# The first of four passes of a hybrid decoder step, rebuilt: load order, folded pooling weight, interleaved norms, other engine for the small sums

### What does this kernel compute?

```python
h = rmsnorm(x)
u, gb, gc, v = split(h @ w_in)                 # 512 channels each
d = trailing_mean(u, windows 2/4/8/16) - u     # group A, four groups of 128 channels
a = einsum('btgc,gcd->btgd', d, w_pool) * pool_scale
b = gb * dwconv3(gc * v)                       # group B, causal
x = x + concat(a, b) @ w_out
h = rmsnorm(x)
val, gate = split(dwconv3(h @ w_up) + bias)    # 2 x 2816 channels
x = x + (silu(gate) * val) @ w_down
y = rmsnorm(x)
```

### Which lines change?

The loads of x come first on their queue, and the weight slots 1 to 3 wait for blocks of x. The column pairs of `w_in` have a new order. `w_pool` times the pooling scale is multiplied into the pooling rows of `w_out` once, in the first pass (`fold`), so that the differences of the means go to stage 2 as they are. In the first pass the first two pairs are multiplied in halves of 256 tokens, between the norms. Norms are objects of two steps (scale, transpose), called apart; stage 2's residual norms, the 84 rows' stage 2 and the start of stage 3 are interleaved (stage 3's first pair in 384 and 128 tokens). The 84 rows' window sums, and two small steps of stage 3, go to GpSimd; the convolution's first tap goes from ScalarE to VectorE. The order of stages 2 and 4 in later passes changes slightly.

```diff
-S1_PAIRS_G = ((("gc", 0), ("v", 0)), (("gb", 0), ("gc", 1)), (("u", 3), ("u", 2)), (("v", 1), ("gb", 1)),
-              (("gc", 2), ("v", 2)), (("u", 1), ("u", 0)), (("gb", 2), ("gc", 3)), (("v", 3), ("gb", 3)))
+S1_PAIRS_G = ((("gc", 0), ("u", 3)), (("v", 0), ("u", 2)), (("gb", 0), ("gc", 1)), (("v", 1), ("u", 1)),
+              (("gb", 1), ("gc", 2)), (("v", 2), ("gc", 3)), (("gb", 2), ("v", 3)), (("gb", 3), ("u", 0)))
...
+        load_x1(0, 0)
         P.op("sp", lambda e: e.dma_start(out=cst_sb[:], in_=cst[:, :]), writes=["cst"], dsem="D_cst")
-        for i in range(4):
+        for i in range(1, 4):
...
+        RES_AFTER = {3: (0, 1), 5: (2,), 7: (3,), 11: (4, 5, 6, 7), 14: (8,), 17: (9,), 20: (10,), 23: (11,),
+                     26: (12,), 28: (13,), 29: (14,)}
+        W_AFTER_X = {1: 2, 2: 3, 3: 3}
...
+                    reads=[("x1", W_AFTER_X[i])] if i in W_AFTER_X else [], writes=[("W", slot)] + extra, dsem=f"D_w{slot}")
...
+            def scale():
+                norm_recip(n, nrows)
+                P.op("dve", lambda e: e.tensor_scalar(out=hbv, in0=src, scalar1=rs_all[0:nrows, n:n + 1], scalar2=None,
+                                                      op0=ALU.mult),
+                     reads=list(srckeys) + [("rs", n)], writes=[hk])
+
+            def turn():
...
+            return Steps(scale, turn)
...
+            hold = []
+            head = {}
+            if small:
+                for pi in range(2):
+                    head[pi] = (next_weights(), [galloc(), galloc()])
+                for c0, mid in ((0, mids[0]), (256, mids[1])):
+                    for pi in range(2):
+                        slot, gg = head[pi]
+                        for half in range(2):
+                            mm_feat(slot, half, hT, [("hT", c0 // 128), ("hT", c0 // 128 + 1)], 256,
+                                    G[gg[half]][:, c0:c0 + 256], gg[half], c0=c0)
+                    mid()
...
+                    fold(2 * pi - 8)
+                    fold(2 * pi - 7)
...
-                    P.op("dve", f, reads=[("Um", b), ("UsH", b), ("UsN", b), "smscr"], writes=["smscr"])
+                    P.op("pool", f, reads=[("Um", b), ("UsH", b), ("UsN", b), ("smscr", b)], writes=[("smscr", b)])
...
-                    P.op("pe", lambda e: e.matmul(so, lhsT=w_pool_sb[:, j, :], rhs=Dsm[j][:, :], start=True, stop=True),
-                         reads=[("Dsm", j), "wpool"], writes=[gk(g2), gt(g2)])
-                    P.op("act", lambda e: e.activation(out=aTs[:, j, :], in_=so, func=AF.Copy, scale=cc(C_PS + j)),
-                         reads=[gk(g2), "cst"], writes=[("aTs", j), gt(g2)])
...
-                P.op("pe", lambda e: e.matmul(G[g2][:, :], lhsT=w_pool_sb[:, j, :], rhs=db[:, :], start=True, stop=True),
-                     reads=[("D", j), "wpool"], writes=[gk(g2), gt(g2), "arS1_pe"])
-                P.op("act", lambda e: e.activation(out=aT[:, j, :], in_=G[g2][:, :], func=AF.Copy, scale=cc(C_PS + j)),
-                     reads=[gk(g2), "cst"], writes=[("aT", j, i) for i in range(4)] + [gt(g2)])
...
+                    out=aT[:, j, :], in0=cur[:, 15:527], scalar=1.0 / W, in1=u[:, 15:527], op0=ALU.mult, op1=ALU.subtract),
...
-            P.op("act", lambda e: e.activation(out=t, in_=cv[:, 0:512], func=AF.Copy, scale=cc(C_CW + 3 * j)),
+            P.op("dve", lambda e: e.tensor_scalar(out=t, in0=cv[:, 0:512], scalar1=cc(C_CW + 3 * j), scalar2=None,
+                                                  op0=ALU.mult),
...
+        def load_wpool():
+            P.op("sp", lambda e: e.dma_start(out=wp_f32, in_=w_pool[:, :]), writes=[("actT", 0, i) for i in range(4)]
+                 + [("actT", 1, i) for i in range(4)], dsem="D_wpool")
+
+        def scale_wpool():
+            for g in range(4):
+                P.op("act", lambda e, g=g: e.activation(out=w_pool_sb[:, g, :], in_=wp_f32[:, g * 128:(g + 1) * 128],
+                                                        func=AF.Copy, scale=cc(C_PS + g)),
+                     reads=[("actT", 0, 0), "cst"], writes=[("wpool", g)])
+
+        def fold(g):
+            gab = (galloc(), galloc())
+            for h in range(2):
+                P.op("pe", lambda e, h=h: e.matmul(G[gab[h]][:, :], lhsT=w_pool_sb[:, g, :],
+                                                   rhs=w_out_sb[:, g, h * 512:(h + 1) * 512], start=True, stop=True),
+                     reads=[("wpool", g), ("wo", g)], writes=[gk(gab[h]), gt(gab[h])])
+            P.op("act", lambda e: e.activation(out=w_out_sb[:, g, 0:512], in_=G[gab[0]][:, :], func=AF.Copy),
+                 reads=[gk(gab[0])], writes=[("wo", g), gt(gab[0])])
+            P.op("act", lambda e: e.activation(out=w_out_sb[:, g, 512:1024], in_=G[gab[1]][:, :], func=AF.Copy),
+                 reads=[gk(gab[1])], writes=[("wo", g), gt(gab[1])])
+            gdone(gab[0])
+            gdone(gab[1])
...
+            ks = S2_KORDER[:5]
+            mm_part(lambda k: aTs[:, k, 0:NSM], lambda k: ("aTs", k), NSM, w_out_sb, WOUT_KEYS, ks, True, False, ga, gb)
+            mid()
+            ks = S2_KORDER[5:]
+            mm_part(lambda k: aTs[:, k, 0:NSM], lambda k: ("aTs", k), NSM, w_out_sb, WOUT_KEYS, ks, False, True, ga, gb)
+            return ga, gb
...
+                if small and j == 0:
+                    for half in range(2):
+                        mm_feat(slot, half, aT, [("aT", k, i) for k in range(8) for i in range(3)], 384,
+                                G[gs[half]][:, 0:384], gs[half])
+                    hook(0)
+                    for half in range(2):
+                        mm_feat(slot, half, aT, [("aT", k, 3) for k in range(8)], 128,
+                                G[gs[half]][:, 384:512], gs[half], c0=384)
+                    slot0, rest0 = slot, post(0, gs, None)
+                    nslot = next_weights()
+                    continue
...
-                P.op("act", lambda e, h=h, c=c: e.activation(out=t[:, h], in_=x[:, h, :, 0:4], func=AF.Identity,
-                                                             scale=cc(C_FW + 3 * c), bias=cc(C_FB + c)),
+                P.op("pool", lambda e, h=h, c=c: e.tensor_scalar(out=t[:, h], in0=x[:, h, :, 0:4],
+                                                                 scalar1=cc(C_FW + 3 * c), scalar2=cc(C_FB + c),
+                                                                 op0=ALU.mult, op1=ALU.add),
...
+            s4_mm(3, ALLK[0:8], True, False, gab)
+            n2[3].step()
+            n2[2].step()
+            s4_mm(3, ALLK[8:16], False, False, gab)
+            n2[3].step()
+            s4_mm(3, ALLK[16:NFF], False, True, gab)
...
+        pump(1)
...
+        nb = [norm1_block(0, 0), norm1_block(0, 1)]
+        nb[0].step()
+        nb[1].step()
+        nb[0].step()
+        nb.append(norm1_block(0, 2))
+        nb[2].step()
+        nb[1].step()
+        nb.append(norm1_block(0, 3))
+        nb[3].step()
+        pbx = []
+
+        def mid0():
+            nb[2]()
+            nb[3]()
+            pbx.append(norm_transpose(xs_sb[0:NSM, :], NSM, ["xs"], hs, "hs", hTs, 0, C_G1, ["hTs"]))
+            pbx[0].step()
...
+        for k in S2_KORDER:
+            s2_mm(0, [k], k == S2_KORDER[0], k == S2_KORDER[-1], gab)
+        n2.append(s2_post(0, 0, gab))
+        for i in range(1, 4):
+            n2.append(s2_block(0, i))
+            n2[i - 1].step()
+            if i == 1:
+                for fn in after:
+                    fn()
             if i >= 2:
-                n2.pop(0)()
-        sm2 = s2_small()
+                n2[i - 2].step()
+        load_gfin()
+        gab_s = s2_small_mm(n2[2].step)
...
+                n2[3]()
+                n2.append(s2_small_post(*gab_s))
+            elif j == 1:
+                n2[4]()
```

More of the change, by code:

```diff
@@ L280, in build_nc @@
         GC = [carve(512)]
-        Dbuf = [carve(256).bitcast(BF16) for _ in range(4)]
         CV = [carve(514) for _ in range(2)]
         TT = [carve(512) for _ in range(2)]
-        assert off == ARENA
+        assert off <= ARENA
         NT1P = 5
@@ L371, in mk_consts @@
                 e.memset(Xcv[i][:, 0, 0:2], 0.0)
-            for i in range(4):
-                e.memset(Dsm[i][:, NMETA:SOFF], 0.0)
+            e.memset(aTs[:, :, NMETA:SOFF], 0.0)
             for i in range(2):
@@ L398, in build_nc @@
             plan.append(("w", wi))
[L399 to L406, removed]
+            plan += [("r", r) for r in RES_AFTER.get(wi, ())]
         assert [i for k, i in plan if k == "r"] == list(range(len(resident)))
@@ L485, in build_nc @@
         hfree = [0, 1, 2]
+        HKI = {("hb", i): i for i in range(3)}
         def next_hb(keep=True):
@@ L521, in build_nc, with stage1 @@
         S1_PAIRS = S1_PAIRS_G
-        def stage1(s):
+        POST_RANK = {("u", False): 0, ("u", True): 0, ("gb", True): 1, ("v", True): 2, ("gc", True): 3, ("gc", False): 1,
+                     ("gb", False): 2}
```

(127 more changed lines are left out.)

302 lines of the change are left out of this document (134 added, 168 removed).

### Where does the old version spend its time?

One profiled execution on the slowest core, in us unless ns is written; L12 is line 12 of the kernel. 1 busy time (PEld: TensorE's weight loads), 2 busy tenths in 40 slices (PEclk: granted clock), 3 DMA queues, 4 the chain that ended last, 5 costly groups with the idle time before them and its releaser, 6 DMA issues.

```text
span 780.4 us, 12763 instructions; the slowest of 8 cores (772.3 to 780.4 us)
## 1 busy us (share of the span) xinstructions
PE 692.4 (89%) x3760; PEld 330.6 (42%) x3760; DVE 501.1 (64%) x878; ACT 365.4 (47%) x850; POOL 194.2 (25%) x359
## 2 busy tenths in 40 slices
PE   1658839888888999999998998999998999999896
PEld 1524325444433455444443444444443444444342
DVE  2465466998867445677867546778766247888523
ACT  2223237877753422376653422566633223766312
POOL 2123002565531100044441000244430000543200
PEclk9989979999999999999999999999999999999998
DMA  8599516899999874299998621599997122980002
GB/s 184 112 155 220 101 29 136 125 169 171 168 203 181 172 177 112 46 210 169 171 152 134 129 109 54 94 170 171 149 148 135 64 99 21 173 134 1 4 16 92
DMA packets 27750, 98.68 MB, mean 126 GB/s; under 512 B 3470, under 2 KB 3982, under 8 KB 27682
## 3 DMA queue, kind: packets, MB, share of 16 engines
q0 software_dynamic: 19584, 70.92, 56.9%
q1 hardware_dynamic: 8098, 26.95, 10.3%
HBM read 158.75 MB, written 10.01 MB: 216 GB/s over the span
## 4 chain that ended last, share of the span: by engine, by line
PE 63%; DVE 13%; DMA 8%; issue 7%; ACT 7%; POOL 0%; DVEq 0%; SPq 0%; ACTq 0%; POOLq 0%
PE G L516 41%; PE G L760 9%; PE G L761 9%; DMA wslot<-w_str 5%; ACT hbuf L449 3%; DMA sm_arena<-xsm 3%; DVE arena L651 2%; DVE aT L476 1%; DVE arena L860 1%; DVE x1b L745 1%; DVE x1b L746 1%; PE TR L472 1%; PE G L738 1%; PE G L737 1%; ACT rs_all L451 1%
## 5 line engine op out<-in xcount | busy, mean ns | idle before, releaser
L834 ACT ACTIVATE arena<-G,cst_sb 128x512 f32<-128x512 f32 x176 | 134.6, 774 | 81.4 <-PE G L516 81.2
L516 PE MATMUL G<-aT,wslot 128*128 128x512 bf16 x736 | 165.0, 381 | 2.4 <-ACT Esave L867 2.2
L851 DVE SCALAR_TENSOR_TENSOR arena<-G,cst_sb,arena 128x512 f32<-128x512 f32 x176 | 124.0, 747 | 47.3 <-ACT Esave L867 34.2
L516 PE MATMUL G<-aT,sm_arena 128*128 128x512 bf16 x672 | 146.3, 379 | 0.0
L760 PE MATMUL G<-w_down_sb,actT 128*128 128x512 bf16 x352 | 134.4, 382 | 3.1 <-POOL actT L871 3.1
L761 PE MATMUL G<-w_down_sb,actT 128*128 128x512 bf16 x352 | 134.4, 382 | 0.0
L860 DVE SCALAR_TENSOR_TENSOR arena<-G,cst_sb,arena 128x512 f32<-128x512 f32 x176 | 125.4, 744 | 4.6
L871 POOL TENSOR_TENSOR actT<-arena 128x512 bf16<-128x512 f32 x88 | 95.5, 1085 | 72.3 <-ACT arena L869 50.3
L516 PEld LDWEIGHTS G<-aT,wslot 128*128 128x128 bf16 x736 | 70.9, 98 | 85.7 <-issue 5.8
L516 PE MATMUL G<-hT,wslot 128*128 128x512 bf16 (+1 forms) x432 | 91.0, 371 | 17.5 <-ACT arena L711 7.0
L516 PEld LDWEIGHTS G<-aT,sm_arena 128*128 128x128 bf16 x672 | 65.7, 98 | 79.3
(11 more groups left out here) (111 smaller groups left out, 660.3 us busy)
## 6 DMA issues: line engine op xcount, KB each, us to landing
wslot<-w_str POOLq DMA_DIRECT2D x70, 512.0 KB, 10.6
sm_arena<-w_str POOLq DMA_DIRECT2D x50, 512.0 KB, 8.4
x1b<-xp SPq DMA_DIRECT2D x13, 512.0 KB, 6.0
yp<-x1b SPq DMA_DIRECT2D x13, 512.0 KB, 2.7
xrot<-xp SPq DMA_DIRECT2D x12, 512.0 KB, 10.1
w_down_sb<-w_down POOLq DMA_DIRECT2D x11, 512.0 KB, 14.0
w_out_sb<-w_out POOLq DMA_DIRECT2D x4, 512.0 KB, 14.2
sm_arena<-xp SPq DMA_DIRECT2D x3, 512.0 KB, 3.2
```

The costliest lines, as they stand in the source:

```text
L516: ins = e.matmul(out_ap, lhsT=wslot[slot][:, k, half * 128:(half + 1) * 128], rhs=rhsT[:, k, c0:c0 + ncols], start=(k == 0), stop=(k == nk ...
L834: P.op("act", lambda e, tp=tp, g=g, c=c, h=h: e.activation(out=tp[:, h, 2:514], in_=G[g][:, :], func=AF.Identity, scale=cc(C_FW + 3 * c), ...
L851: P.op("dve", lambda e, tp=tp, g=g, c=c, h=h: e.scalar_tensor_tensor(out=tp[:, h, 1:513], in0=G[g][:, :], scalar=cc(C_FW + 3 * c + 1), in1 ...
```

### How long did it take before?

| | |
|---|---|
| time, median of 3 | 781.21 us (780.71 to 782.46) |
| profiled execution | 782.01 us, span of the slowest core 780.4 us |
| spans of the cores | 772.3 to 780.4 us, granted clock 0.975 to 0.985 |
| TensorE (PE) busy | 692.4 us (89%) |
| VectorE (DVE), ScalarE (ACT), GpSimd (POOL) busy | 501.1, 365.4, 194.2 us |
| DMA moved | 98.68 MB, mean 126 GB/s |
| chain that ended last | PE 63%, DVE 13%, DMA 8%, issue 7%, ACT 7% |

### What did the forecast say?

The prediction took TensorE to bound the kernel, idle mainly in the first pass. Its terms, 10.5 + 6.5 + 14 + 2 - 4, summed to 29 us of gain, for 752 us, range 738 to 769.

### What happened to the run time?

Faster: a run takes 3.7% less time than it did.

The changed kernel takes 753.23 us (749.45 to 755.30), against 781.84 us for the kernel before in the same comparison: a ratio of 0.963, 95% interval 0.9589 to 0.9671, 28.6 us faster. The predicted time was 752 us. All times are medians over executions in which neither half of the chip showed a lower granted clock; the other executions, 2 to 16% longer, are left out.

What follows compares the result with a forecast made beforehand.

Steps and rivals of the forecast that it cites:

- The start of stage 1: First pass: stage 1 starts on half the tokens at 17 us instead of 27.67, a gain of 10.5 us.
- earlier on TensorE is earlier at the end: First pass: all before stage 3 lies ahead of TensorE's other work, so its earlier start moves the end by nearly as much.
- Stage 1: First pass: stage 1 takes 43 us with the fold instead of 49.5, VectorE nearly binding; a gain of 6.5 us.
- Stage 2: First pass: stage 2 takes 25 us instead of 39, norm chains running under decode rows and stage 3's first 384 tokens; gain 14.
- The loads' give-back: First pass: the earlier start removes idle time in which weight loads ran ahead; 4 us given back.
- The later passes: Passes after the first: pooling matmuls and their evacuations fall away, a gain of about 2 us.
- hardly stands idle: After the first pass: TensorE, which bounds the kernel, was said to have hardly any idle time.
- The strongest way to the other side: Stages 1 and 3: GpSimd's sums delay weight loads, 30 pairs late by 1.2 us each, ending at 788 us; slower 0.04.

### Why was the prediction right in its sum and wrong in its terms?

**The measured cause.** The kernel became 28.6 us faster (781.84 to 753.23 us) because TensorE lost idle time: 12 us up to the start of the second pass, and 16 us in the passes after it. The largest single part is the fold: w_pool is multiplied into w_out once, so that no pooling matmul waits for VectorE's window sums any more. With the pooling matmuls put back the changed kernel took 764.3 us, 11.1 more, and with this fold alone the kernel before took 775.5 us, 5.4 less (it paid there for the fold itself in the second pass). The next is the interleaving of norm steps: with the norms put back in their old places the kernel took 759.7 us, 6.5 more, nearly all of it after the first pass.

**The sum.** The prediction was 752 us, five terms: stage 1 of the first pass starts earlier (10.5 us), stage 1 is shorter (6.5), stage 2 is shorter (14), the later passes lose the pooling matmuls (2), and weight loads take back 4; 29 us of gain, and 753.23 us came. By how much earlier each stage began (medians of the eight cores) the terms came as 8.2 - 5.9 + 19.6 + 16.6 - 9.9 = 28.6 us: errors of up to 15 us that cancelled. That the sum fits is luck.

**The start of stage 1** was to come 10.5 us earlier, and came 8.2 us earlier (27.1 to 18.9). The start itself came nearly as forecast, but the step "earlier on TensorE is earlier at the end" failed. With the old start put back stage 1 began 10.5 us later, and the time rose by 1.4 us only, to 754.6 us. The lead was lost in the first two column pairs: they took 17.8 us with the early start and 10.0 with the old one, so that the third pair began 2.7 us earlier and not 10.5. The early start has only half the tokens; the other half waits for its norms, as the old start did.

**Stage 1** was to shrink from 49.5 to 43 us, and grew from 49.9 to 55.4. The fault was to set its length from busy time, 33 us of matmuls and VectorE's 13 of 20 us, with each pair at its full pace of 4.07 us. The first two pairs, 8 us of that sum, took 17.8: on the slowest core their pieces wait for the second weight slot (1.26 us) and for a norm (2.13 us), and the first 32 matmuls on 256 columns start 0.22 us apart, which is the pace that 512 columns have later, although the profile gives a granted clock of 1.00 there. The fold is 3.2 us more: without it the stage took 52.2 us. Two later waits of 3.91 and 2.84 us for VectorE, after each of which 16 matmuls took 5.0 to 5.3 us in place of 3.6, are also missing from the busy times, but they are there with the old start too (3.62 and 3.59 us), so they are not what the early start costs.

**Stage 2** was to shrink by 14 us, and shrank by 18.8 (39.0 to 20.2). The reason given, the norm chains under other matmuls, is most of it: with the norms put back the stage took 33.3 us. But their work went into stage 3, which then took 100.5 us in place of 112.9. Stages 2 and 3 of the first pass together took 142.8 us before, 133.1 after, and 133.9 with the norms put back, so the interleaving gained less than 1 us there. The prediction had counted a boundary that moved as time won.

**The loads' give-back** was set at 4 us, because after an earlier start the weight loads have less idle time to run ahead in, and stage 3 of the first pass grew by 9.5 (103.4 to 112.9). The runs lay this growth to the norms and not to the loads. The norm work that moved in is 12.4 us (100.5 with the norms put back), and the new places of w_down's loads take about 3 off (115.7 with the old places in the changed kernel, 99.8 with the new ones in the kernel before). With seven of these loads left out the stage took 108.0 us, but the kernel before had to make them there as well. No run shows a give-back through the earlier start: with the old start put back the stage took 112.7 us.

**The later passes** were to give 2 us, and gave 16.6. This is the step that failed by most. The 2 us are about the pooling matmuls' own time, 12 of 0.2 us, and leave out the waits in TensorE's order: stage 1 of the third pass was 31.60 us with 28.55 busy before, and is 27.63 us with all of it busy now. That TensorE "hardly stands idle" after the first pass was wrong by the trace of the kernel before: it was busy 531.62 of 558.20 us from the second pass on, a share of 95% in which 26.6 us of idle time don't show. In the third pass 3 us of them are in stage 1, and about as much is around the norms in stage 2 (28.9 us before, 25.5 after).

**The strongest way to the other side** was that GpSimd, which issues the weight loads in order, issues them late because the window sums of the 84 extra rows, which it took over, stand ahead of them. With these sums and the two small steps of stage 3 put back on VectorE and ScalarE the kernel took 753.3 us, the same. GpSimd does issue two loads of stage 1 late (core 5: at 51.61 and 57.28 us, behind its sums, for slots whose last matmuls had ended at 44.61 and 48.68), but TensorE waited for neither: the move costs and gives nothing that can be measured in the kernel's time.

**What stays open.** Of the first pass's 12 us, the new places of w_down's loads explain 2 to 3 (put on the kernel before alone they gave 2.1 us of time, and pass 2 began 2.8 us earlier; with the old places the changed kernel began pass 2 2.0 us later and ended at the same time), and start, norms and small sums undone together 4. The fold explains none: without it pass 2 began 1.6 us earlier. If these parts add up, some 7 us are left by difference for the column order, the earlier release of accumulator banks and the convolution's first tap on VectorE, which no run undoes.

### What carries over to other kernels?

A small matmul that waits for a slower engine's chain costs TensorE its place in the order, not its 0.2 us: where a fixed weight can be multiplied into the next one, do it once, and count the waits it ends in each pass. A busy share of 95% can hide more than the change you are pricing. When a stage begins earlier or gets shorter, follow the lead to the next fixed points before calling it gain (here 10.5 us at the first pair had become 2.7 at the third, and 21.9 us at stage 3 had become 12.0 at the second pass); work that crosses a stage's boundary isn't saved. And undo parts both alone and together: three parts (the start, the norms, the small sums) that moved the second pass by at most 1 us each moved it by 4 as one.

### What did the runs show of the hardware that was not expected?

A window sum of 128 x 288 f32 took 0.45 us on VectorE before, and takes 1.12 us on GpSimd after; those of 256 columns 0.42 and 0.61. The Trainium skill, GPSIMD Engine Reference, section 4.1 Engine selection, advises against GpSimd for two-input elementwise work and puts it at about twice as slow; here it is 1.5 to 2.5 times, and the time of the kernel doesn't show it. First the two sums on VectorE before (core 5), then GpSimd's groups of them after (count, busy us, mean ns, idle before), all in stage 1 of the first pass:

```profile
47.13 0.45 DVE L607 TENSOR_TENSOR sm_arena<-sm_arena 128x288 f32<-128x288 f32 x1
...
47.79 0.42 DVE L607 TENSOR_TENSOR sm_arena<-sm_arena 128x256 f32<-128x256 f32 x1
```

```profile
L636 POOL TENSOR_TENSOR gfin_sb<-sm_arena 128x288 f32<-128x288 f32 x1 | 1.1, 1123 | 0.0
...
L636 POOL TENSOR_TENSOR gfin_sb<-gfin_sb 128x256 f32<-128x256 f32 x1 | 0.6, 607 | 0.0
```

While GpSimd made these sums (46.31 to 51.53 us), VectorE became slower: its four window adds over the 512 tokens took 4.17 us on every core, against 3.26 with the small sums put back on VectorE, where GpSimd made none (3.39 in the kernel before). So the move gave VectorE less than the sums' own time. First the changed kernel (core 5), then with the sums put back (core 0):

```profile
46.37 4.17 DVE L678 TENSOR_TENSOR arena<-arena 128x526 f32<-128x526 f32 x4
```

```profile
46.07 3.26 DVE L678 TENSOR_TENSOR arena<-arena 128x526 f32<-128x526 f32 x4
```

The convolution's first tap, one multiply of 128 x 512 f32 by a column, took 706 ns on ScalarE and takes 487 ns on VectorE, while VectorE's two-input forms of the same size take 690 to 750. First the group before, then after, in stage 1 of pass 3:

```profile
L718 ACT ACTIVATE arena<-arena,cst_sb 128x512 f32<-128x512 f32 x3 | 2.1, 706 | 0.0
```

```profile
L740 DVE TENSOR_SCALAR arena<-arena,cst_sb 128x512 f32<-128x512 f32 x3 | 1.5, 487 | 0.5 <-DVE arena L735 0.4
```

The price of a wait can be more than the wait. After three idle times of TensorE of 0.9 to 1.6 us between 81 and 86 us in the kernel before, its matmuls of 512 columns start 0.43 us apart, and 0.22 apart from 89 us on; the granted clock was 0.66 from 84 to 89 us and 1.00 from 89 to 97 (timeline of TensorE, core 3):

```profile
87.45 0.63 PE L760 MATMUL G<-w_out_sb,aT 128*128 128x512 bf16 x1
87.88 0.63 PE L761 MATMUL G<-w_out_sb,aT 128*128 128x512 bf16 x1
...
91.41 0.38 PE L761 MATMUL G<-w_out_sb,aT 128*128 128x512 bf16 x1
91.63 0.38 PE L760 MATMUL G<-w_out_sb,aT 128*128 128x512 bf16 x1
```

These are the two levels of 1.2 and 2.4 GHz. The Trainium skill, TensorE: Matmul & The Clock Gate, section "Wait — 56ns, not 53.3ns?", gives 426.7 and 215.7 ns between starts for them, and the trace agrees. In the stretches of the first pass the granted clock was 0.91 in stage 1 and 0.95 in stage 3 after, so some of that busy time is slow time. The slow pace does not follow every wait: with the old start put back, 16 matmuls of 512 columns took 3.61 us after one wait of 3.62 us, and 6.51 after the next, of 3.59.
